# Attention of a hybrid layer: from three-product splits by unit to plain fp32 by pairs of heads

## What was changed

- No tensor of the attention is split any more; products are plain fp32, on the raw q, k and v.
- A step handles a pair of units: two heads of one chunk of 128 channels, one query tile. The scores of the two heads take rows 0 to 63 and 64 to 127 of the array and alternate; their values go into column halves 0 to 63 and 64 to 127 and alternate too.
- A pair uses all four score banks, so the scores of a step wait for both logits of the step before.
- The halo tokens are the third step. Their q lies in 32 rows for each chunk, so that scores and values go over four groups of 32 columns of the array, and softmax runs on 128 rows in place of 16.
- Transposed probabilities are copied out of PSUM once: three of the four copies of a step by ScalarE, one by VectorE. Before, ScalarE wrote a high part and VectorE a low part for every one.
- The bias has four buffers in place of two. The mask and the first two biases are loaded, and the two masked by GpSimd, in the stage before; the load is issued there ahead of the last eight pieces of modulation weights. Two chunks of merge weights are loaded in the middle of the attention in place of its end.

```diff
@@ the stage before (local) @@
+                if n == PIECES - KD:
+                    sp.dma_start(core.mask[:, :, :], d["mask"]).then_inc(bias_in, 16)
+                    for h in range(2):
+                        sp.dma_start(core.bias_first[:, h, CTX:], d["rpb"][h, 0]).then_inc(bias_in, 16)
...
+            pool.memset(core.bias_first[:, :, 0:CTX], 0.0)
+            pool.wait_ge(bias_in, 16 * 3)
+            for h in range(2):
+                first = core.bias_first[:, h, CTX:]
+                nc.gpsimd.tensor_tensor(first, first, core.mask[:, 0, :], ALU.add).then_inc(masked, 1)
+            pool.wait_ge(masked, 2)
@@ attention @@
+    steps = [0, 1, HALO, *range(2, PAIRS)]
+    units_of = lambda step: (2 * step, 2 * step + 1)
...
+            def load_bias(u):
+                hp, a = place(u // 2)
+                if u >= 4:
+                    sp.wait_ge(logits, u - 3)
+                sp.dma_start(bias(u)[:, CTX:], d["rpb"][2 * hp + u % 2, a]).then_inc(bias_in[u % 4], 16)
...
+            def pair_scores(step):
+                hp, a = place(step)
                 mine, first = ds(2 + P * a, P), GRID_W * 2 * a
-                triple(out[:, 0:CTX], q_hi[at, c, mine], q_lo[at, c, mine], kx_hi[at, c, :], kx_lo[at, c, :])
+                out = [s_ps[:, 2 * b:2 * b + 2, :].rearrange("p a b -> p (a b)") for b in range(2)]
+                for b in range(2):
+                    nc.tensor.matmul(out[b][:, 0:CTX], q[rows(b), hp, mine], kx[rows(b), hp, :], start=True, stop=True)
                 for lo, n in ((0, BANK - CTX), (BANK - CTX, NB - BANK + CTX)):
-                    keys = ds(first + lo, n)
-                    last = triple(out[:, CTX + lo:CTX + lo + n], qr_hi[at, c, mine], qr_lo[at, c, mine], k_hi[at, c, keys], k_lo[at, c, keys])
+                    for b in range(2):
+                        last = nc.tensor.matmul(out[b][:, CTX + lo:CTX + lo + n], q_rot[rows(b), hp, mine], k[rows(b), hp, ds(first + lo, n)],
+                                                start=True, stop=True)
                 last.then_inc(scores, 1)
...
+                group = lambda c: ds(HALO_ROWS * c, HALO_ROWS)
                 for c in range(KH):
-                    triple(s_ps[0:HQ, 0, 0:CTX], qh_hi[:, 0, mine], qh_lo[:, 0, mine], kx_hi[:, c, :], kx_lo[:, c, :], *ends)
...
+                    nc.tensor.matmul(s_ps[group(c), 0, 0:CTX], qh[:, 0, c, :], kx[:, c, :], start=True, stop=True)
+                for g in range(2):
+                    for c in range(KH):
+                        last = nc.tensor.matmul(s_ps[group(c), 1 + g, 0:HALF_WIN], qh[:, 1, c, :], k[:, c, ds(HALF_WIN * g, HALF_WIN)], start=True, stop=True)
...
+            def pair_values(step, i):
+                hp, a = place(step)
+                for bank in range(2):
+                    pe.wait_ge(turned[bank], turn(step, 1) + 1)
+                free_outputs(i)
+                for n in range(KEYS):
+                    tokens = slice(0, P if n < KEYS - 1 else LAST)
+                    tile = n if n < CXT else n + a
+                    for b in range(2):
+                        last = nc.tensor.matmul(o_ps[rows(b), i % 2, 0:P], v[tokens, tile, ds(HEAD_DIM * (2 * hp + b), HEAD_DIM)],
+                                                pt[tokens, units_of(step)[b] % E_BUFS, n, :], start=(n == 0), stop=(n == KEYS - 1))
+                last.then_inc(pv, 1)
...
+            for i in range(len(steps) + 2):
+                if i < len(steps):
+                    free_scores(i)
+                    if steps[i] == HALO:
+                        halo_scores()
+                    else:
+                        pair_scores(steps[i])
+                turning = steps[i - 1] if 1 <= i <= len(steps) else None
+                if turning == HALO:
                     halo_flip()
+                elif turning is not None:
+                    flip(turning, 0)
+                if i >= 2:
+                    if steps[i - 2] == HALO:
+                        halo_values(i - 2)
+                    else:
+                        pair_values(steps[i - 2], i - 2)
+                if turning is not None and turning != HALO:
+                    flip(turning, 1)
...
@@ VectorE, one step @@
+                if step == HALO:
+                    halo_logits()
+                elif step is not None:
+                    logit(step, 0)
+                    logit(step, 1)
+                    normalise(units_of(step)[0])
...
+                if turning is not None and turning != HALO:
+                    take(turning, 1, 1)
+                if step == HALO:
+                    halo_normalise()
+                elif step is not None:
+                    normalise(units_of(step)[1])
```

More of the change, by code:

```diff
@@ L50 @@
 NB = NB_ROWS * GRID_W
+HALO_ROWS = P // KH
 CXT = CTX // P
@@ L1599, in attention_phase @@
     d, vec = core.d, core.vec
-    UNITS = N_HEADS * TILES
+    PAIRS = N_HEADS * TILES // 2
     EXT = CTX + NB
     E_BUFS = 4
-    HQ = 2 * N_HEADS
     EXT_H = CTX + WIN
+    KEYS = 7
+    LAST = EXT - (KEYS - 1) * P
+    HALO = "halo"
+    steps = [0, 1, HALO, *range(2, PAIRS)]
+    units_of = lambda step: (2 * step, 2 * step + 1)
     with ExitStack() as ctx:
         sb, ps, sem, sems = scope(nc, ctx, "att")
[L1607 to L1615, removed]
-        stat = sb("stat", [P, E_BUFS + 1, 8])
[L1617 to L1622, removed]
@@ L1633, in attention_phase @@
[L1633 to L1636, removed]
+        flipped = [sem(f"flipped{b}") for b in range(2)]
+        turned = [sem(f"turned{b}") for b in range(2)]
@@ L1637, in attention_phase @@
+        pv, o_out = sem("pv"), sem("o_out")
+        h_scores, h_logits, h_largest, h_neg_max, h_exp, h_inverse, h_normed, h_pv, h_own, h_pick, h_out = (
+            sem(n) for n in ("h_scores", "h_logits", "h_largest", "h_neg_max", "h_exp", "h_inverse", "h_normed", "h_pv", "h_own", "h_pick", "h_out"))
         block_ctx = ExitStack()
         block = block_ctx.enter_context(nc.Block())
-        whole = slice(None)
-        parts = [(core.raw["kx"], kx_hi, kx_lo, whole), (core.raw["q"], q_hi, q_lo, whole), (core.raw["q_rot"], qr_hi, qr_lo, whole)] + [
-            (k_raw, k_hi, k_lo, c) for c in range(KH)]
@@ L1643, in attention_phase @@
[L1643 to L1653, removed]
@@ L1656, in attention_phase, with bias, place, rows @@
-        halo_chunks = [(P * t, P if t < CXT + WT else LAST_KEYS, t) for t in range(KEY_TILES)]
+        def bias(u):
+            return (core.bias_first, bias_more)[u // 2 % 2][:, u % 2, :]
+        def place(step):
+            return divmod(step, TILES)
+        def rows(b):
+            return slice(HEAD_DIM * b, HEAD_DIM * b + HEAD_DIM)
+        def turn(step, b):
+            i = steps.index(step)
+            return sum(1 if s == HALO else 2 for s in steps[:i]) + b
+        halo_chunks = [(P * t, P if t < CXT + WT else LAST_KEYS) for t in range(KEY_TILES)]
@@ L1669, in _ @@
+            for u in range(4, 2 * PAIRS):
+                load_bias(u)
+                if u == 8:
+                    for c in range(EARLY):
+                        sp.dma_start(core.early[:, c, :, :], d["w_merge"][c]).then_inc(early_in, 16)
             sp.wait_ge(early_in, 16 * EARLY)
@@ L1672, in _ @@
         def _(pool):
[L1673 to L1682, removed]
@@ L1683, in _, with add_mask @@
-            pool.wait_ge(const_in, 16 * 5)
-            pool.wait_ge(v_split, 2)
+            def add_mask(u):
+                come = 16 * (u // 4) + (16 if u % 4 >= 2 else 0)
+                pool.wait_ge(bias_in[u % 4], come)
+                nc.gpsimd.tensor_tensor(bias(u)[:, CTX:], bias(u)[:, CTX:], mask[:, place(u // 2)[1], :], ALU.add).then_inc(masked, 1)
+            pool.memset(qh[:, :, :, :], 0.0).then_inc(qh_zeroed, 1)
+            pool.memset(bias_more[:, :, 0:CTX], 0.0).then_inc(bias_zeroed, 1)
@@ L1685, in _ @@
+            pool.memset(bias_h[:, 0:CTX], 0.0).then_inc(bias_zeroed, 1)
+            pool.memset(e[:, :, EXT:], 0.0).then_inc(e_zeroed, 1)
+            for u in (2, 3):
+                add_mask(u)
+            pool.wait_ge(const_in, 16 * 4)
             nc.gpsimd.tensor_tensor(bias_h[:, CTX:], bias_h[:, CTX:], mask_h[:, :], ALU.add).then_inc(halo_bias, 1)
-            for u in range(UNITS):
-                pool.wait_ge(bias_in[u % 2], 16 * (u // 2) + 16)
-                nc.gpsimd.tensor_tensor(bias[:, u % 2, CTX:], bias[:, u % 2, CTX:], mask[:, u % TILES, :], ALU.add).then_inc(masked, 1)
+            for u in range(4, 2 * PAIRS):
+                add_mask(u)
@@ L1690, in _, with free_scores @@
         @block.tensor
         def _(pe):
[L1692 to L1697, removed]
+            def free_scores(i):
+                if i == 0:
+                    return
+                before = steps[i - 1]
+                if before == HALO:
                     pe.wait_ge(h_logits, 1)
-                out = s_ps[:, 2 * (u % 2):2 * (u % 2) + 2, :].rearrange("p a b -> p (a b)")
+                else:
```

(169 more changed lines are left out.)

195 lines of the change are left out of this document (58 added, 137 removed).

## What the kernel has to compute

```python
s_nb = einsum('bqhd,bkhd->bhqk', q_r, kb) * scale + bias       # 8 grid rows of 64 keys
s_nb = where(band_mask, s_nb, -inf)                            # 16 columns around the query
s_cx = einsum('bqhd,bchd->bhqc', qp_r, k_ctx) * scale          # 256 context keys, q without rotation
probs = softmax(concatenate([s_nb, s_cx], axis=-1), axis=-1)
return (einsum('bhqk,bkhd->bqhd', probs[..., :n_nb], vb)
        + einsum('bhqc,bchd->bqhd', probs[..., n_nb:], v_ctx))
```

## The kernel as it stood

| what | us |
|---|---|
| median of 3 runs | 996.38 (993.36 to 996.51) |
| the profiled execution's own time | 991.74 |
| its span on the slowest core (core 1; all cores: 977.9 to 990.0) | 990.0 |
| PE busy | 869.3 (88%) |
| DVE busy | 700.0 (71%) |
| ACT busy | 419.6 (42%) |
| POOL busy | 401.6 (41%) |

### Its profile

One profiled execution on the slowest core, in us unless ns is written; L12 is line 12 of the kernel. 1 busy time (PEld: TensorE's weight loads), 2 busy tenths in 40 slices (PEclk: granted clock), 3 DMA queues, 4 the chain that ended last, 5 costly groups with the idle time before them and its releaser, 6 DMA issues. The chain is left out here.

```text
span 990.0 us, 12989 instructions; the slowest of 8 cores (977.9 to 990.0 us)
## 1 busy us (share of the span) xinstructions
PE 869.3 (88%) x4884; PEld 718.0 (73%) x4884; DVE 700.0 (71%) x1040; ACT 419.6 (42%) x694; POOL 401.6 (41%) x203
## 2 busy tenths in 40 slices
PE   3578999999997899898897985998878799999995
PEld 0145777777783666566897984687768799999994
DVE  3848598888967799996977887577260679988003
ACT  3555466656533222220523104355224375766432
POOL 1444303030010278782234102232135187987982
PEclk9959999999999899999898987699989799999998
DMA  8942030210124232225457872122525065566651
GB/s 224 293 172 85 21 96 23 69 59 28 58 86 172 86 107 88 82 94 177 169 138 221 244 253 79 49 73 91 195 86 166 20 208 178 173 189 179 185 171 43
DMA packets 53318, 126.96 MB, mean 128 GB/s; under 512 B 6073, under 2 KB 11713, under 8 KB 53256
## 3 DMA queue, kind: packets, MB, share of 16 engines
q1 hardware_dynamic: 46930, 113.95, 36.2%
q10 hardware_dynamic: 6326, 12.18, 4.1%
HBM read 118.30 MB, written 5.77 MB: 125 GB/s over the span
## 5 line engine op out<-in xcount | busy, mean ns | idle before, releaser
L1256 POOL TENSOR_TENSOR ring_w_lo<-ring_w_raw,ring_w_hi 128x1024 fp32r<-128x1024 f32 x74 | 180.2, 2451 | 85.1 <-ACT ring_w_hi L1251 84.4
L315 POOL TENSOR_TENSOR front_xsum<-front_xsum,front_sq 128x512 f32<-128x512 f32 (+1 forms) x35 | 47.0, 1342 | 179.9 <-ACT front_sq L499 176.0
L131 PE MATMUL front_bank<-front_act_hi,front_w_hi 128*128 128x512 f32 x256 | 111.6, 436 | 9.1 <-DVE front_act_lo L683 9.1
L131 PE MATMUL up_acc<-ffn_hi,ring_w_hi 128*128 128x258 f32 x352 | 101.1, 287 | 8.2 <-DVE ffn_lo L2284 5.7
L1251 ACT ACTIVATE ring_w_hi<-ring_w_raw 128x1024 fp32r<-128x1024 f32 x74 | 77.8, 1055 | 60.0 <-DMA ring_w_raw<-in_w_down 31.8
L132 PE MATMUL front_bank<-front_act_lo,front_w_hi 128*128 128x512 f32 x256 | 102.3, 399 | 0.0
L133 PE MATMUL front_bank<-front_act_hi,front_w_lo 128*128 128x512 f32 x256 | 102.2, 399 | 0.0
L132 PE MATMUL up_acc<-ffn_lo,ring_w_hi 128*128 128x258 f32 x352 | 100.6, 286 | 0.0
L133 PE MATMUL up_acc<-ffn_hi,ring_w_lo 128*128 128x258 f32 x352 | 100.4, 285 | 0.0
L1016 PE MATMUL hy_own<-hy_x_own,hy_w_own 128*128 128x260 f32 x320 | 76.0, 394 | 5.8 <-DMA hy_w_own<-in_w_in 5.8
L1016 PEld LDWEIGHTS hy_own<-hy_x_own,hy_w_own 128*128 128x128 f32 x320 | 62.5, 196 | 23.2 <-DMA hy_w_own<-in_w_in 7.4
(11 more groups left out here) (377 smaller groups left out, 2349.6 us busy)
## 6 DMA issues: line engine op xcount, KB each, us to landing
ring_w_raw<-in_w_up SPq DMA_DIRECT2D x44, 512.0 KB, 3.6
loc_wm_and_sum<-in_w_mod SPq DMA_DIRECT2D x64, 256.0 KB, 3.9
ring_w_raw<-in_w_down SPq DMA_DIRECT2D x22, 512.0 KB, 3.5
hy_w_own<-in_w_in SPq DMA_DIRECT2D x20, 512.0 KB, 4.1
front_wm<-in_w_mod SPq DMA_DIRECT2D x8, 1024.0 KB, 16.2
x_group<-in_x SPq DMA_DIRECT2D x24, 256.0 KB, 3.0
att_bias<-in_rpb SPq DMA_DIRECT2D x16, 288.0 KB, 2.8
front_w_raw<-in_w_in SPq DMA_DIRECT2D x8, 512.0 KB, 12.9
```

The source lines that it names most:

```text
L131: nc.tensor.matmul(out, w_hi, x_hi, start=first, stop=False)
L315: nc.gpsimd.tensor_tensor(out, out, sq[:, k % 2, 0:width(g)], ALU.add).then_inc(x_used, 1)
L1256: self.nc.gpsimd.tensor_tensor(self.lo[:, slot, :, :], self.raw[:, slot, :, :] if there is None else there, self.hi[:, slot, :, :].bitcast ...
```

## Timing with the edit

The edit saved 3.5% of the run time.

The kernel took 961.70 us (median), the kernel before 994.87 us beside it: a ratio of 0.9653, 95% interval 0.9616 to 0.969. One of its four executions took 1008.73 us, with a granted clock of 0.86 to 0.89 on four of its cores, and is left out of the ratio.

The account below looks back on a forecast made before the run. TensorE was taken to bound attention, VectorE close behind: nine 5.6 us steps, 50 us, plus 3 and 5 make 58 for 100, saving 42. Less 2 for the load and 2 for uneven cores, 996.4 - 38 = 958 us, range 944 to 973.

Parts of the forecast that it names:

- The stage would shrink from 100 to 58 us: Attention stage: nine steps are 50 us, with 3 us ahead and 5 behind make 58 in place of 100, 42 saved.
- The opening: Start of attention: every split removed, first scores can start at about 602; 3 us ahead of the steps.
- A step of 5.6 us, set by three engines close together: Attention, one pair of units: TensorE 5.3 us, VectorE 4.8, ScalarE 4.5, plus a wait for both logits, about 5.6 us.
- The estimate for TensorE, 5.3 us a pair: Attention, one pair of units: about 1.9 us of scores, 1.7 of transposes, 1.7 of values.
- TensorE set the pace before the change too, with VectorE close behind: Attention of the kernel before: sixteen units at 4.4 us each, TensorE setting the pace, VectorE close behind.
- Column groups overlap, row halves probably, less cleanly: Array sharing: modulation's 64 instructions add up to 53 us in 11.6, so column groups overlap; row halves expected, no row shows it.
- The earlier load gives back some 2 us: End of the stage before attention: loading mask and first biases competes with modulation weights, costing some 2 us.
- Uneven cores, another 2 us: Whole kernel: uneven cores give back another 2 us of the 42 saved.
- The time the other way, 1033 us, if nothing overlaps and the clock stays at 1.2 GHz: Attention: a pair takes about 15 us of TensorE, the stage some 137 us, kernel 1033 us; chance of slower 0.03.
- The sum of 958 us: Whole kernel: 996.4 - 38 = 958 us, range 944 to 973; chance of faster 0.96.

## Looking back

### Why the prediction was right, and where a term was off

The main cause of the outcome: the attention stage went from 98.0 to 57.2 us on the mean of the cores. TensorE sets its pace, and there 18.8 us come from two products sharing the array: with the two heads' products issued one head after the other the stage took 76.0 us. The other 22.0 us stay even then. Most of them, 14.7 us, lie ahead of the first softmax, where before TensorE stood 7.8 us for the splits on core 1, then did the halo tokens' scores and stood 2.6 us more for their logits. Another 8.4 us lie between first and last softmax and are not taken apart by a run; in part they are the halo's values, which took 7.3 us of TensorE before, part of them at the low clock, and 1.96 us over four column groups. The single plain product in place of three split ones is in there too, unpriced.

- **The stage would shrink from 100 to 58 us.** It did, 98.0 to 57.2 us. The opening was put at 3 us and took 3.2 to the first logits.
- **A step of 5.6 us, set by three engines close together.** The step was 5.26 us, and TensorE set it: in the middle of the stage its groups follow each other without a wait for another engine. VectorE was close, 4.94 us busy a step (given as 4.8); ScalarE was not, 3.81 us (given as 4.5). With the two heads' values issued one head after the other the values grew by 1.80 us and the step grew by the same, 5.26 to 7.06 us. The estimate for TensorE, 5.3 us a pair, was right in its sum; its parts were scores 1.6 (given as 1.9), transposes 1.8 (1.7) and values 1.8 (1.7).
- **TensorE set the pace before the change too, with VectorE close behind.** From first to last logits TensorE was busy 60.1 of 64.4 us, but VectorE only 44.5 (means of the cores), so VectorE was not close then.
- **Column groups overlap, row halves probably, less cleanly.** Both overlap. The prediction's reading for column groups was too strong, though: the 64 instructions of the modulation product add up to 53 us in 11.6, but the 320 of the plain product, which share nothing, add up to 126 us in 76.0 as well. At the plain price, 0.475 us for two instructions of 260 columns, the 64 of 512 columns would need about 30 us, an estimate. So they do overlap, some 2.6 times and not over four. Values over two column halves took 1.83 us alternated and 3.63 us head by head. Scores over two row halves took 1.61 us, and still 2.14 us head by head. The Trainium skill, page "TensorEngine Tiling (Array Packing)", section "Tiling Modes", says that tiles operate independently and that different ones can run their loads and products in parallel. By that, both orders should gain, and the trace agrees for the alternated one; for the columns head by head, 3.63 us show that parallel work takes neighbours of different halves.
- **The earlier load gives back some 2 us.** This is the term that was mis-sized: the stage before grew by 7.3 us. With load and additions moved into the attention it took 133.3 in place of 139.1 us, so 5.8 us are theirs. With the additions alone moved it took 137.6 us, so about 1.5 us are the additions' and 4.3 us the bytes'; 1.5 of the 7.3 us stay open. The forecast named the competition with the modulation weights and priced it too low. Where the load was put, those weights come at nearly the rate that the queues give: on core 3 before the change the DMA engines were busy 0.87 to 0.90 of the time from 575 to 590 us. 1.15 MB more push later pieces back and VectorE's sums with them; TensorE then waited 8.3 us for the sums on that core in place of 3.3. Beside GpSimd's additions the last seven sums took 7.06 to 7.64 us in place of 5.9. Moving the load half way up the queue brought only 1.1 us, but that place is as busy; 480 to 500 us, with 0.26, was not tried.
- **Uneven cores, another 2 us.** They cost nothing: the slowest core's span was 6.4 us above the mean of the cores before (990.0 against 983.6) and 6.5 us after (958.5 against 952.0). In the place of this term stand 1.3 us in the feed-forward stage and 0.9 us in the stages ahead. No run tells why; the feed-forward stage, edited in none of the kernels run, took 211.6 to 215.4 us in the others, so its 1.3 us are within the scatter.
- **The time the other way, 1033 us, if nothing overlaps and the clock stays at 1.2 GHz.** Neither came about. The low clock was there at the opening, 0.51 granted ahead of the first logits, where the scores of the first pair took 3.1 us; from there to the last logits it was 0.94 on the mean.

The sum of 958 us came 3.7 us under the 961.7 us measured. It took 38 us off a start of 996.4; the two medians differ by 33.2 us. By stages of the profiled executions, which differ by 31.5 us, the miss is the 5.3 us too little in the stage before and 1.2 us too much in the attention. That the total came closer than the change is luck: the kernel before, beside it, ran 1.5 us faster than 996.4.

### What to carry to other kernels

When small products are packed into halves of the array, the order in which they are issued decides whether they share it: alternate the halves, above all those of columns (1.83 against 3.63 us for the same 28 instructions). Before moving a load out of a stage, look whether the stage that is to take it has idle transfer time at the place where the load will stand: here load and additions cost 5.8 us there and saved 4.0 us here, and no gain for the kernel is shown. And in a kernel of closed stages, compare stage by stage and core by core: the stage before took 138.6 to 139.5 us in four kernels that run the same code there, so a shift of 1.5 us can just be read, which the kernel's own time hides.

### What the hardware showed that was not expected

Products on one half of the rows started ahead of products of the other half that had been issued earlier. With the scores issued as 2, 4, 2 and 4 instructions, the first of the second head's started at 644.08 us, before three of the first head's four window instructions, and the whole set took 2.14 us. Three sets on core 0 start in the same order. The Trainium skill, page "TensorE: Matmul & The Clock Gate", section "Part 3: Packing small matmuls — row/col tiling", says that matmuls start and end in program order and only weight loads are pulled ahead. The trace differs, and the length of the set bears it out: in program order six products of 0.475 us would need 2.85 us, less at most one overlap at the seam between the heads, so some 2.4 us. Between column halves nothing of the kind shows: issued head by head, 28 instructions took 3.63 us, 0.13 us each, as over the whole array.

VectorE's scaling of 832 columns, 0.65 us as a rule, took 1.84 us at times. In the step from 639.78 us on core 3 it did so beside GpSimd's addition of the mask:

```profile
639.77 3.13 POOL L1696 TENSOR_TENSOR att_bias_more<-att_bias_more,loc_mask 128x576 f32<-128x576 f32 x2 [2.49 <-DMA att_bias_more<-in_rpb]
639.78 1.85 DVE L1907 TENSOR_SCALAR att_e<-att_e,att_stat 128x832 f32<-128x832 f32 x1
```

For the scaling no run isolates this. For the sums of the modulation weights one does: seven in a row took 7.06 to 7.64 us beside GpSimd's additions, and 5.88 to 5.91 us when those were moved into the attention.
